# A hybrid RWKV and gMLP layer on 8 cores: the first FFN's down projection taken from seven-product blocks to plain accumulation in three chunks

### What is the reference?

```python
h = x + 0.5 * swiglu(rms_norm(h, norm_ffn1), ffn1_w1, ffn1_w3, ffn1_w2)   # D_FF = 2816, D = 1024, 1024 tokens
n = rms_norm(h, norm_mix); z = n @ w_in                                    # then RWKV-7 and gMLP groups
h = h + concat(rwkv, sgu) @ w_out
h = h + 0.5 * swiglu(rms_norm(h, norm_ffn2), ffn2_w1, ffn2_w3, ffn2_w2)    # own 128 rows only
...
def swiglu(x, w1, w3, w2): return (silu(x @ w1) * (x @ w3)) @ w2
```

### What was edited?

The up projections keep seven products; the down projection becomes plain: for each of three chunks (4, 4 and 3 groups), each of 8 output tiles k and each token half h, one PSUM accumulation over the chunk's feature tiles. That is (8 + 8 + 6) x 16 x 3 = 1056 matmuls. The four hidden tiles of a group are stored as they are (1 MB per group, two stage buffers in turn) and reloaded whole, one load per group, split by ACT (`high_unit`) and DVE (`low_unit`, 128x2048). POOL takes no part in the up and down stages any more except for the squares; `hidden_sums`, `add_shared`, `down_sums` and the shared tiles are gone.

```diff
-ORDER = (1, 5, 6, 2, 7, 3, 4)
+PRODUCTS = (1, 6, 2, 5, 4, 7, 3)
-READS = (("u2", 6), ("u4", 5), ("c11", 2), ("u3", 7), ("c12", 3), ("c22", 5), ("c21", 4))
+READS = (("u2", 6), ("c11", 2), ("u4", 5), ("u3", 7), ("c22", 5), ("c21", 4), ("c12", 3))
-CHUNK_GROUPS = (2, 3, 3, 3)
+CHUNK_GROUPS = (4, 4, 3)
-    UP_ORDER = [(v, p) for p in (1, 2, 5, 6) for v in (0, 1)] + [(v, p) for v in (0, 1) for p in (7, 3, 4)]
+    UP_ORDER = [(v, p) for ps in ((1, 2), (5,), (6,), (7,), (4,), (3,)) for v in (0, 1) for p in ps]
+    DOWN_ORDER = [(c, k, h) for c in range(len(CHUNK_GROUPS)) for k in range(KD) for h in range(HALVES)]
@@ SP
             def store_hidden(g):
-                sp.wait_ge(hid_in["low"], g + 1)
-                sp.dma_start(hid_scratch[g], stage[:].rearrange("p m s c -> p (m s c)")).then_inc(hid_in["stored"], 16)
+                sp.wait_ge(ffn["hid"], 4 * (g + 1))
...
+            def load_down(i):
+                if i == 0:
                     up_done(sp, UPS - 1, 2)
+                elif i == 1:
                     up_done(sp, UPS - 1, 7)
+                else:
+                    down_passed(sp, *DOWNS[i - 2], 1)
...
+            load_group(1)
+            load_group(2)
+            load_x_again(0)
+            load_group(3)
             load_down(0)
+            load_x_again(1)
             load_down(1)
+            store_hidden(GROUPS - 1)
+            load_x_again(2)
+            load_x_again(3)
+            for i in range(2, len(DOWNS)):
+                load_down(i)
+                if 2 <= i < 6:
+                    load_group(i + 2)
+                if 10 <= i < 13:
+                    load_group(i - 2)
+                if i in (17, 18):
+                    load_unit(i - 17)
@@ PE
+            def down_product(c, k, h):
+                i = DOWNS.index((c, k))
+                pe.wait_ge(down_in["low"], i + 1)
+                bank_free((c, k, h))
+                n, g0 = CHUNK_GROUPS[c], group_of(c)
+                for f in range(2 * n):
+                    g, tile = g0 + f // 2, f % 2 * 2 + h
+                    if k == 0 and f % 2 == 0:
+                        pe.wait_ge(unit_in["low"], g + 1)
+                    at = f * P
+                    done = triple(psum[:, BANK[c, k, h], :], down_high[i % 2][:, at:at + P], down_low[i % 2][:, at:at + P],
+                                  unit_high[g][:, tile, :], unit_low[g][:, tile, :], f == 0, f == 2 * n - 1)
...
-            for h in range(HALVES):
-                mean_squares(h)
-            for v, p in UP_ORDER:
+            mean_squares(0)
+            up_product(*UP_ORDER[0])
+            mean_squares(1)
+            for v, p in UP_ORDER[1:]:
                 up_product(v, p)
@@ DVE
             for v in range(2, UPS):
...
+                if more:
+                    up_sums(v + 1)
+                    low_up(v + 1, 0)
+                else:
+                    low_unit(1)
                 read_product(v, "u2")
...
                 read_product(v, "u3")
+                read_product(v, "c22")
+                if not more:
+                    for g in (2, 3):
+                        low_unit(g)
+                    low_down(0)
+                read_product(v, "c21")
                 read_product(v, "c12")
+            for i, (c, k) in enumerate(DOWNS):
+                if i + 1 < len(DOWNS):
+                    low_down(i + 1)
+                if 3 <= i < 7:
+                    low_unit(i + 1)
+                if 11 <= i < 14:
+                    low_unit(i - 3)
+                if i in (18, 19):
+                    low_win(i - 18)
+                add_hidden(c, k, 0)
+                if i >= 16:
+                    if k > 0:
+                        low_mix(2 * k - 1)
+                    low_mix(2 * k)
+                add_hidden(c, k, 1)
+            low_mix(2 * KD - 1)
```

More of the change, by code:

```diff
@@ L2050, in _ @@
+            for n in range(2 * (KD - 1), 2 * KD):
+                high_mix(n)
+                square_mix(n)
             for h in range(HALVES):
@@ L2162, in read_product @@
                         when(dve, ffn["hid"], 4 * g)
-                    else:
-                        when(dve, hid_in["stored"], 16 * g)
-                        if g == 0:
-                            dve.wait_ge(x_in["low"], X_LOW[7])
-                else:
-                    for before in {"u4": ("u2",), "c11": ("u2",), "u3": ("u4",), "c12": ("u4",), "c22": ("u3",), "c21": ("c22",)}[op]:
-                        dve.wait_ge(ffn["read"], READ_AT[s, before])
-                dve.tensor_tensor(stage_tile(s, out), psum[:, BANK[s, p], :], stage_tile(s, other), ALU.add).then_inc(ffn["read"], 1)
@@ L2182, in down_sums @@
-            def down_sums(q):
-                dve.wait_ge(down_loaded[q % 2], 16 * (q // 2 + 1))
-                weight_sums(down_parts(down_full, q), ffn["sum"], 4 * (UPS + q))
-            def low_down(q, piece):
-                part = PIECES[piece]
-                high, low, full = (down_parts(x, q)[:, part, :] for x in (down_high, down_low, down_full))
-                dve.wait_ge(ffn["high"], 3 * (UPS + q) + piece + 1)
-                dve.wait_ge(ffn["sum"], 4 * (UPS + q) + 4)
-                dve.tensor_tensor(low, full, high.bitcast(F32), ALU.subtract).then_inc(ffn["low"], 1)
@@ new lines, in read_product, with low_unit @@
+                dve.tensor_tensor(tile_of(v, out), psum[:, BANK[v, p], :], tile_of(v, other), ALU.add).then_inc(ffn["read"], 1)
+                if v % 2 == 1 and op in HIDDEN:
+                    dve.wait_ge(ffn["read"], READ_AT[v, op])
+                    dve.wait_ge(ffn["silued"], 4 * g + HIDDEN.index(op) + 1)
+                    dve.tensor_tensor(tile_of(v, out), tile_of(v, out), silu_tile[out], ALU.mult).then_inc(ffn["hid"], 1)
+            def low_unit(g):
+                dve.wait_ge(unit_in["high"], g + 1)
+                dve.tensor_tensor(unit_low[g][:], unit_full[g][:], unit_high[g][:].bitcast(F32),
+                                  ALU.subtract).then_inc(unit_in["low"], 1)
@@ L2579, in _ @@
+            for piece in range(3):
+                low_up(2, piece)
+            for v in (0, 1):
+                read_product(v, "c12")
             for v in range(2, UPS):
                 more = v + 1 < UPS
-                sums, low, at = (up_sums, low_up, v + 1) if more else (down_sums, low_down, 0)
-                sums(at)
-                if v % 2 == 1:
-                    low(at, 0)
+                if v == 13:
+                    low_unit(0)
+                if more:
+                    up_sums(v + 1)
+                    low_up(v + 1, 0)
+                else:
+                    low_unit(1)
```

587 lines of the change are left out of this document (212 added, 375 removed).

### What did one profiled run look like?

The page is one execution under the profiler, slowest core; times in us unless marked ns, Lnnn a source line. Parts: engine busy times, 40 slices in busy tenths (PEclk is TensorE's granted clock), DMA queues, the critical chain, the costliest instruction groups (busy, mean ns, idle before and its releaser), DMA issues. The chain is left out here.

```text
span 1330.5 us, 15803 instructions; the slowest of 8 cores (1306.9 to 1330.5 us)
## 1 busy us (share of the span) xinstructions
PE 1141.8 (86%) x6004; PEld 920.4 (69%) x6004; DVE 872.8 (66%) x1042; ACT 516.9 (39%) x592; POOL 394.1 (30%) x225
## 2 busy tenths in 40 slices
PE   2679999989999996557959995999899999969986
PEld 1457887778877775346848784667688899837874
DVE  4886878678777783465727686637768733458764
ACT  3532323333323334264444543423532234236743
POOL 0001220122201220334415466323431100147982
PEclk9899999999999998879989997999989789979989
DMA  6014234442344429986381611100026423389970
GB/s 201 16 32 157 92 133 158 158 158 100 123 158 158 161 98 308 319 277 220 117 309 34 235 57 47 38 32 0 33 60 163 112 64 95 114 293 304 324 252 17
DMA packets 78236, 190.50 MB, mean 143 GB/s; under 512 B 29897, under 2 KB 33993, under 8 KB 76754
## 3 DMA queue, kind: packets, MB, share of 16 engines
q1 hardware_dynamic: 75680, 182.08, 41.1%
q10 hardware_dynamic: 2482, 7.41, 1.8%
HBM read 145.43 MB, written 44.04 MB: 142 GB/s over the span
## 5 line engine op out<-in xcount | busy, mean ns | idle before, releaser
L1164 PE MATMUL psum<-b_high,up_high 128*128 128x512 f32 x616 | 246.4, 400 | 33.9 <-DVE up_low L2143 15.6
L1166 PE MATMUL psum<-b_high,up_low 128*128 128x512 f32 x616 | 244.1, 396 | 0.0
L1165 PE MATMUL psum<-b_low,up_high 128*128 128x512 f32 x616 | 244.0, 396 | 0.0
L1164 PE MATMUL psum<-b_unit,down_high 128*128 128x512 f32 x308 | 126.6, 411 | 64.4 <-DVE down_low L2191 52.9
L1164 PEld LDWEIGHTS psum<-b_high,up_high 128*128 128x128 f32 x616 | 118.6, 193 | 64.1 <-DVE up_low L2143 28.9
L998 POOL TENSOR_TENSOR hT<-hT,a_own 128x512 f32<-128x512 f32 x64 | 106.5, 1675 | 156.1 <-DVE a_own L2211 129.5
L979 POOL TENSOR_TENSOR stage<-stage 128x512 f32<-128x512 f32 x11 | 17.6, 1602 | 448.0 <-DVE stage L2175 448.0
L1165 PEld LDWEIGHTS psum<-b_low,up_high 128*128 128x128 f32 x616 | 118.6, 193 | 24.8 <-issue 0.2
L1166 PEld LDWEIGHTS psum<-b_high,up_low 128*128 128x128 f32 x616 | 118.1, 192 | 25.4
L1165 PE MATMUL psum<-b_unit,down_high 128*128 128x512 f32 x308 | 124.3, 404 | 0.0
L1166 PE MATMUL psum<-b_unit,down_low 128*128 128x512 f32 x308 | 123.9, 402 | 0.0
(11 more groups left out here) (294 smaller groups left out, 2244.0 us busy)
## 6 DMA issues: line engine op xcount, KB each, us to landing
hid_scr<-stage SPq DMA_DIRECT2D x11, 3584.0 KB, 11.5
unit_full<-hid_scr SPq DMA_DIRECT2D x77, 512.0 KB, 14.9
slot<-in_ffn_w SPq DMA_DIRECT2D x15, 2048.0 KB, 11.9
up_full<-in_ffn_up SPq DMA_DIRECT2D x44, 512.0 KB, 3.8
down_full<-in_ffn_w SPq DMA_DIRECT2D x12, 768.0 KB, 5.1
raw<-in_w_in ACTq DMA_DIRECT2D x13, 512.0 KB, 4.3
raw<-in_w_in SPq DMA_DIRECT2D x9, 512.0 KB, 3.4
xs<-in_xT SPq DMA_DIRECT2D x8, 512.0 KB, 14.5
```

What stands on the lines that cost most here:

```text
L1164: pe.matmul(acc, weights_high, high, start=first, stop=False)
L1165: pe.matmul(acc, weights_high, low, start=False, stop=False)
L1166: return pe.matmul(acc, weights_low, high, start=False, stop=last)
```

### What were the times without the change?

| what | us |
|---|---|
| median of 3 runs (lowest, highest) | 1333.25 (1330.61, 1380.36) |
| the profiled execution | 1332.3 |
| span of its slowest core (core 1), on which all rows below are | 1330.5 |
| spans of the 8 cores | 1306.9 to 1330.5 |
| TensorE busy, VectorE busy, ScalarE busy, GpSimd busy | 1141.8, 872.8, 516.9, 394.1 |
| bytes read from HBM, written (one core) | 145.43 MB, 44.04 MB |

### Faster or slower?

New time over old: 0.9289, so faster.

| what | before | after |
|---|---|---|
| median, lowest to highest of 4 runs (us) | 1331.93 (1327.32 to 1380.36) | 1238.3 (1230.77 to 1249.52) |
| profiled execution | 1332.3 | 1238.77 |
| spans of the 8 cores | 1306.9 to 1330.5 | 1221.7 to 1236.5 |
| bytes read, written (one core) | 145.43, 44.04 MB | 116.59, 15.20 MB |

The ratio is 0.9289, 95% interval 0.9227 to 0.9351: 93.6 us less where 97.8 were forecast.

What follows compares the result with a forecast made beforehand. TensorE's products bound most of it, but the down stage was bound by 39 MB of seven-tile activations going out and back. Gains 8.0 + 27.7 + 2.6 + 40.8 + 18.7 = 97.8 off 1332.3 gave 1235 us, range 1215 to 1265.

Steps and rivals of the forecast that it cites:

- start, gapless beginning: Start of the up stages: VectorE's new order moves the gapless start from 67.4 to 59.4 us, gain 8.0.
- up stages 2 to 21: Up projections behind the start: without POOL's sums, ACT's 3584-column rounding and `low_hidden`, all 27.7 us lost are won.
- gap: Between up and down stages: VectorE's own order leaves 5.2 us instead of 7.8, gain 2.6.
- down stage: Down projection: 1056 products at 0.2267 us plus 1.7 for a restart, 241.1 us against 281.9, gain 40.8.
- into the next GEMM: From the last down matmul to the second w_in unit: 13.5 us instead of 32.2, gain 18.7.
- rest: Last part of the kernel, not touched by the change: stays at 494.6 us.
- the up stages keep their stalls: Rival, up stages: if `up_low` is late for another reason than the hidden tiles, the 27.7 stay: 1262 us, chance 0.10.
- rival of late weights: Down stage: w2 weights come late for each block; at 19.9 us of landing it grows by 144, to 1379; chance 0.05.
- that rival's 20 us: Rival, last part: cores arrive more nearly together under heavy DMA and it gives 20 us back: 1254, chance 0.08.
- by the row there is no such level here: Unbroken matmuls: no 13/16 clock limit, which would cost 152 us more (1387); rival of a 0.90 clock: 1308, chance 0.03.

Runs made afterwards that it cites:

- Experiment 2: Two edits of the kernel before: GpSimd's four hidden sums replaced by a one-column write, 1296.9 us; 1 MB stored per group instead of 3.5 MB, 1289.1 us.
- experiment 3: Changed kernel with the last feature tile of each down accumulation left out (144 of 1056 matmuls): 1211.5 us.
- experiment 1: Changed kernel plus 2.5 MB DRAM to DRAM copies: behind each hidden store and group reload, 1365.4 us; ahead of w2 loads from block 2 on, 1439.6 us.
- a_means_first: Changed kernel, VectorE reordered in start and last up stage, second half's mean squares and root put before first product's work: 0.9141 of the kernel before.
- a_same: The changed kernel run again unedited, as scale for the order experiments: lowest run 1231.82 us.
- a_traffic_ahead: Changed kernel with a 2.5 MB DRAM to DRAM copy ahead of each w2 load from block 2 on: 1439.6 us.

### Why was the prediction right, and where it was not?

| step | forecast | measured | |
|---|---|---|---|
| start, gapless beginning | 67.4 to 59.4: 8.0 | 97.7 - 168 x 0.2267 = 59.7: 7.7 | right by errors that cancel |
| up stages 2 to 21 | 27.7 | 25.1 | mis-sized by the restart, half of the cause |
| gap | 5.2 | 5.12 | right |
| down stage | 241.1 | 242.0 | right |
| into the next GEMM | 13.5 | 13.8 | right |
| rest | 494.6 | 494.3 | agrees by chance |

*Start.* The first split of stage 2 was forecast to end at 97.3 and TensorE began at 97.75. That came about by errors that cancel. The second inverse started at 46.78 and not at 48.55. VectorE waited three times: 1.98 us for ScalarE's rounding, which the sum had at 1.9, and 1.21 for the load of stage 2's weights and 1.97 for a SiLU, which it did not have. And its queued operations follow each other more closely than their durations say (61.14, 63.34 and 65.54 for operations of 2.28 us), which took about 1 us off.

*Up stages.* They end at 481.2 and not at 478.3. What the sum lacked is the restart: I set none in stage 2 and 1.7 us in the down stage. 1680 matmuls took 383.5 us, 2.6 more than at 0.2267 each, so 25.1 of the 27.7 us were won, and 1056 also took 2.6 more. As to the cause, my step named only POOL's sums, ACT's 3584 columns and `low_hidden`. Experiment 2 shows the other half: the 3.5 MB store. The new kernel takes out both, so the sum could not tell. The rival "the up stages keep their stalls" is out: not one wait after stage 2.

*Down.* Products at 0.2267 us, all on the path (experiment 3); weights in time; traffic in their queue makes waits like the old ones, and the old trace has its longest gap behind such a load (experiment 1). The prediction read the earlier trace rows as 9 tenths or full over slices 16 to 19 and again at 21; the row has 9, 9, 8, 6 and 8, which changes none of its terms. The rival of late weights was at 19.9 us of landing, the kernel at 3.6; the mechanism is real, as 22.0 and 19.9 us of landing made of it 181 us.

*Rest.* 494.6 was core 1 of before. Its eight cores took 475.6 to 494.6, mean 485.2; after, 477.6 to 494.3, mean 485.9. The part did not give back in the change itself, so that rival's 20 us are out. That the slowest core of after has 494.3 too is chance; part of it is its clock:

*The clock.* The prediction set aside the Trainium skill's rule (TensorE: Matmul & The Clock Gate, Seeing it yourself) with "by the row there is no such level here". That sentence fell. Cores 5, 6 and 7 of after in 1100 to 1180 us (length, busy us and count of each engine, clock, DMA):

```profile
1100.00:1180.00 80.00, 76.73 (x359) 63.56 (x358) 58.61 (x24) 54.77 (x27) 71.49 (x16) 0.98 0.98 313
...
1100.00:1180.00 80.00, 77.08 (x301) 63.72 (x301) 50.23 (x22) 49.41 (x23) 67.68 (x14) 0.81 0.92 293
...
1100.00:1180.00 80.00, 77.15 (x302) 63.83 (x301) 49.98 (x22) 49.75 (x23) 67.67 (x15) 0.81 0.89 278
```

Two cores did 301 matmuls where the others did 349 to 362; their spans are 1235.8 and 1236.5, the mean of the other six 1225.8, the longest of them 1230.2. So some 6 us of the profiled time are the clock, an estimate from these spans; the run in which all cores were granted 0.96 took 1230.77, 4 us under the forecast, which had taken the slowest core's last part. The nearness of 1235 to the measured 1238.3 is thus in part luck. What did hold is that in this execution the unbroken matmuls themselves were not slowed: 0.99 over 383 and 242 us.

### To carry over

Before a step is credited with a stall, follow the stalled buffer once around: where several links in different queues make one turn, the turn's length against the matmuls of the same stretch says how much must be taken out; here either of two links did it. A restart of TensorE costs its gap and then the lower clock (here 3.25 us and 3.0 more), so an order that only shortens a gap can win twice. And when a change orders two engines' queues to fit each other, undo it in both or the experiment measures a new stall.

### What was not expected of the hardware?

In these traces a granted level of 0.81 comes to pairs of cores, for 80 to 150 us, at places that change from run to run. In a_means_first it came to cores 6 and 7 in the up stages, in unbroken matmuls; 105 to 200 us of cores 5 and 6:

```profile
105.00:200.00 95.00, 95.00 (x421) 78.67 (x420) 62.99 (x80) 27.66 (x33) 0.00 (x0) 1.00 0.24 77
...
105.00:200.00 95.00, 95.00 (x363) 79.07 (x362) 55.67 (x69) 21.15 (x25) 0.00 (x0) 0.81 0.21 76
```

Those two ended the up stages at 492.7 and 491.1, the other six at 469.3 to 474.0. Matmuls there stand 0.262 us apart, neither the 0.227 of the upper level nor the 0.427 of the lower. The Trainium skill (TensorE: Matmul & The Clock Gate, Seeing it yourself) puts a limiter at 13/16 on a whole die once three of its cores run dense matmuls; the trace agrees on the level (0.81) and not on the extent: all eight cores ran dense matmuls together for the down stage's 240 us (core 7 at 0.99) in the profile after, and where the level came in a_means_first, core 5 of the same die kept 1.00. In other executions all four cores of a die had a lower mean clock (0.877 to 0.902 in one of `a_same`, 1312.2 us). What sets it off stays open; no run here varied it.

Copies from DRAM to DRAM, issued by eight cores at once, took 20 us for 2.5 MB in the median of a_traffic_ahead, some 127 GB/s for each core, less than half of what I had assumed.
